# Another order of VectorE's work around a gated delta recurrence, and one weight subtraction moved from GpSimd to VectorE

## What was changed

In `decays` VectorE makes beta, the decay logits and the gates first, with the low parts of the x rows in two lots (four rows while ScalarE makes the softplus, four after the gates) and those of the context last. In a step, `low_qz(new + 1, 0)` moves from after the third tap of v's convolution to before its first, and `low_qz(new + 1, 1)` from right after the norm columns to behind head `old`'s last chunk and the output norm. ScalarE's rounding of the next q and z block moves ahead of its draining of v. The low part of head 2's k and v block is made by VectorE at the end of step 1, instead of by GpSimd after it has solved head 0.

```diff
@@ GpSimd, gdn
                     nc.gpsimd.tensor_copy(W2, W.rearrange("p j i -> p i j")).then_inc(solved, 1)
                     pool.wait_ge(solved, h + 1)
-                    if h + 2 <= GH:
+                    if 0 < h <= GH - 2:
                         low_kv(h + 2)
@@ ScalarE, gdn
+                        high_qz(new + 1)
                         projected("v", new, 2, SEQ)
-                        high_qz(new + 1)
                         projected("vc", new, 2, CTX)
@@ VectorE, decays
+            def low_rows(ks):
+                for k in ks:
+                    dve.wait_ge(xg_hi_set, k + 1)
+                    signal(tt_(xn_r[:, k, :], xn[:, k, :], x_hi_g[:, k, :], ALU.subtract), xg_lo_set)
+
             def decays(_):
                 signal(nc.vector.memset(pb, 0.0), conv2_done)
                 t = full(aux, aux_full)
                 b = bank(t, True)
-                for k in range(DT):
-                    dve.wait_ge(xg_hi_set, k + 1)
-                    signal(tt_(xn_r[:, k, :], xn[:, k, :], x_hi_g[:, k, :], ALU.subtract), xg_lo_set)
-                for j, (ks, v) in enumerate(hc_parts):
-                    dve.wait_ge(hc_hi_set, j + 1)
-                    signal(tt_(hc_lo[:, ks, :], hc[:, ks, :], v, ALU.subtract), hc_lo_set)
                 for c in range(CH):
...
                 signal(stt(s_, u, -1.0, u, ALU.mult, ALU.min), gate_set)
+                low_rows(range(4))
                 dve.wait_ge(soft_set, 1)
                 step(stt(s_, u, 0.0, s_, ALU.max, ALU.add))
                 for c in range(CH):
...
                     step(ins) if c < CH - 1 else signal(ins, gate_set)
+                low_rows(range(4, DT))
+                for j, (ks, v) in enumerate(hc_parts):
+                    dve.wait_ge(hc_hi_set, j + 1)
+                    signal(tt_(hc_lo[:, ks, :], hc[:, ks, :], v, ALU.subtract), hc_lo_set)
@@ VectorE, gdn, one step
                         tr(old, 3)
                         sn(old, 3)
+                    if new < GH:
+                        low_qz(new + 1, 0)
                     conv(new, 2, (0,))
...
                     conv(new, 2, (2,))
-                    if new < GH:
-                        low_qz(new + 1, 0)
...
                         signal(ins, col_set)
-                    if new < GH:
-                        low_qz(new + 1, 1)
                     if live:
                         tr(old, 5)
...
+                    if new < GH:
+                        low_qz(new + 1, 1)
                     before(new, 0)
                     before(new, 1)
                     after(new, 0)
                     before(new, 2)
                     after(new, 1)
+                    if new == 1:
+                        dve.wait_ge(kv_hi_set, 3)
+                        signal(tt_(ring_r[:, B_RAW, 0:2 * DT * P], ring[:, B_RAW, 0:2 * DT * P], ring_r[:, B_HIGH, 0:2 * DT * P],
+                                   ALU.subtract), kv_lo_set)
```

## The program it belongs to

```python
h  = modulate(rms(x, norm_attn), ...)          # 512 x 1024
hc = modulate(rms(ctx, norm_attn), ...)        # 256 x 1024
q, k, v, z, beta_logit, decay_logit = split(h @ w_in)     # 8 heads of 128; the same of hc
q, k, v = silu(conv5(...)); q, k = l2norm(q), l2norm(k)
beta = sigmoid(beta_logit); g = -exp(a_log) * softplus(decay_logit + dt_bias)
# per head and direction, 6 chunks of 128 (2 of ctx, 4 of x): a unit triangular system is solved, then
for chunk in chunks:
    v_new = u - w @ s;  o = q_dec @ s + qk @ v_new;  s = s * g_last + k_dec.T @ v_new
y = rms(o) * norm * silu(z)
```

## The kernel as it stood

| | us |
|---|---|
| median of 3 runs | 4273.75 (4262.18 to 4285.06) |
| the profiled execution, and its span | 4275.11, 4273.3 |
| PE, DVE, ACT, POOL busy | 3979.9, 2269.3, 1311.8, 1578.0 |

### Profiler output for the unedited kernel

One profiled execution on the slowest core, in us unless ns is written; L12 is line 12 of the kernel. 1 busy time (PEld: TensorE's weight loads), 2 busy tenths in 40 slices (PEclk: granted clock), 3 DMA queues, 4 the chain that ended last, 5 costly groups with the idle time before them and its releaser, 6 DMA issues.

```text
span 4273.3 us, 50376 instructions
## 1 busy us (share of the span) xinstructions
PE 3979.9 (93%) x20030; PEld 3206.5 (75%) x20030; DVE 2269.3 (53%) x3216; ACT 1311.8 (31%) x1774; POOL 1578.0 (37%) x862
## 2 busy tenths in 40 slices
PE   7997999989999999999979998878898899899999
PEld 6756888777888888876568887767777666787887
DVE  6598525475514451575985245556775448414322
ACT  3332222355222322233322223423332225423221
POOL 3312444311444244433124442467676000243443
PEclk9998999999999899999989998889899789999999
DMA  6211232311232223222013321111112122222232
GB/s 187 90 40 50 109 113 80 112 40 70 84 119 84 87 80 122 88 75 99 30 50 127 113 87 48 44 43 52 39 46 64 52 90 73 75 91 82 90 109 73
DMA packets 101226, 342.56 MB, mean 80 GB/s; under 512 B 44416, under 2 KB 47616, under 8 KB 72320
## 3 DMA queue, kind: packets, MB, share of 16 engines
q1 hardware_dynamic: 85520, 293.78, 19.9%
q10 hardware_dynamic: 15472, 45.56, 3.5%
HBM read 322.00 MB, written 17.30 MB: 79 GB/s over the span
## 4 chain that ended last, share of the span: by engine, by line
PE 76%; DVE 14%; issue 3%; POOL 3%; ACT 3%; DMA 1%; SPq 0%; DVEq 0%; ACTq 0%; POOLq 0%
PE bank L1049 18%; PE bank L1050 18%; PE bank L1051 18%; PE bank L1257 2%; PE bank L1552 1%; PE bank L1554 1%; PE bank L1553 1%; DVE work L3181 1%; PE bank L1282 1%; POOL tab L880 1%; PE bank L1803 1%; POOL tab L878 1%; PE bank L1247 1%; PE bank L1872 1%; PE bank L1832 1%
## 5 line engine op out<-in xcount | busy, mean ns | idle before, releaser
L898 POOL TENSOR_TENSOR w_lo<-ring,w_hi 128x2048 fp32r<-128x2048 f32 (+2 forms) x200 | 776.5, 3883 | 1130.0 <-ACT w_hi L2012 1101.3
L1049 PE MATMUL bank<-x_hi,w_hi 128*128 128x512 f32 x1584 | 617.4, 390 | 3.9 <-POOL w_lo L898 3.9
L1051 PE MATMUL bank<-x_hi,w_lo 128*128 128x512 f32 x1584 | 616.4, 389 | 0.0
L1050 PE MATMUL bank<-x_lo,w_hi 128*128 128x512 f32 x1584 | 616.2, 389 | 0.0
L2012 ACT ACTIVATE w_hi<-ring 128x2048 fp32r<-128x2048 f32 (+2 forms) x200 | 322.1, 1611 | 712.8 <-PE bank L1051 711.8
L1049 PE MATMUL bank<-h_hi,w_hi 128*128 128x512 f32 x960 | 373.9, 389 | 0.4
L1050 PE MATMUL bank<-h_lo,w_hi 128*128 128x512 f32 x960 | 373.5, 389 | 0.0
L1051 PE MATMUL bank<-h_hi,w_lo 128*128 128x512 f32 x960 | 373.5, 389 | 0.0
L1049 PEld LDWEIGHTS bank<-x_hi,w_hi 128*128 128x128 f32 x1584 | 297.4, 188 | 66.9 <-POOL w_lo L898 5.2
L1051 PEld LDWEIGHTS bank<-x_hi,w_lo 128*128 128x128 f32 x1584 | 297.3, 188 | 62.0
L1050 PEld LDWEIGHTS bank<-x_lo,w_hi 128*128 128x128 f32 x1584 | 297.4, 188 | 61.0
(11 more groups left out here) (555 smaller groups left out, 8318.9 us busy)
## 6 DMA issues: line engine op xcount, KB each, us to landing
ring<-stream SPq DMA_DIRECT2D x194, 1024.0 KB, 4.8
ring<-stream SPq DMA_DIRECT2D x64, 704.0 KB, 4.0
ring<-stream SPq DMA_DIRECT2D x36, 512.0 KB, 3.4
ring<-stream ACTq DMA_DIRECT2D x17, 1024.0 KB, 4.9
xn<-first_mods SPq DMA_DIRECT2D x8, 1024.0 KB, 6.8
x<-x_keep ACTq DMA_DIRECT2D x3, 2048.0 KB, 8.7
ring<-stream SPq DMA_DIRECT2D x4, 1088.0 KB, 5.8
bias_rows<-work ACTq DMA_DIRECT2D x1, 4096.0 KB, 45.9
```

The lines of the kernel that those rows point to most:

```text
L898: nc.gpsimd.tensor_tensor(w_lo[:, j % 2, 0:cols], ring[:, places[k], 0:cols], w_hi[:, j % 2, 0:cols], ALU.subtract).then_inc(wlo_set, 1)
L1049: mm(b[:], hi[:, at + k, :], rhs_hi, start=(k == 0), stop=False)
L1050: mm(b[:], hi[:, at + k, :], rhs_lo[:, k, :], start=False, stop=False)
L1051: ins = mm(b[:], lo[:, at + k, :], rhs_hi, start=False, stop=(k == kt - 1))
```

## Forecast, written ahead of the run

TensorE was taken to set the pace, busy 61.4 us of a 70 us step, so only its waits could be won: 5 + 6 + 2.5 + 3 = 16.5 us, giving 4257 us, between 4243 and 4272.

## Timing with the edit

Change in run time: +0.37%.

The kernel after the change took 4292.75 us (median of 10 runs, 4282.23 to 4298.01) against 4275.86 us for the kernel before on the same chip: a ratio of 1.0037, 95% interval 1.0022 to 1.0053, so slower by 17 us. The profiled execution took 4294.46 us, its span is 4292.7 us.

The account below looks back on a forecast made before the run.

Parts of the forecast that it names:

- The gates ahead of the low rows: In `decays`, gates made first: about half of TensorE's 9.5 us wait is won, 5 us.
- The wait for the low half of q and z in the first steps: TensorE's 8.7 us wait for `low_qz` in two steps: it counts in step 0, 2 to 3 us won.
- The third head's low keys on VectorE: Head 2's k and v: TensorE projects during the solve, then waits for solved blocks; 6 us won of an 11.3 us wait.
- The later steps: VectorE's two halves move to points where it waits for TensorE anyway: 0.5 us a step, 3 us won.
- strongest way to the other side: Second half ahead of the differences adds 1.3 us a step in 8 steps, slow first steps return little: 4277 us.

## Afterwards

### Why the prediction was wrong

It forecast 4257 us, faster by 17 us; measured were 4292.75 us, slower by 17.

**The main cause.** VectorE's second low half of the next head's q and z (128x1024, both inputs in SBUF) was moved to the moment when GpSimd runs its own subtraction of 128x2048, 4.5 to 4.8 us in one instruction. VectorE's instruction is done only about 1.1 us after GpSimd's has ended, roughly the 1.2 us that it takes alone: the half takes 5.40 us instead of 1.23, or the output product just ahead of it takes 4.1 to 4.7 us instead of 0.7. Behind it stand the operations on the decay differences, which empty the PSUM bank that TensorE needs for the first products of the next step. In the step between the blocks of heads 4 and 5 TensorE's wait there grew from 2.0 to 8.0 us, and then the clock stood at 0.50 for 5 us where it had been 1.00. A step took about 79 us instead of 72 to 74 (one of 78.6 in the kernel before). With only this half put back the kernel took 4264.4 us; with only this half moved in the kernel before it took 4302.9 us against 4277.8; and with VectorE's order as changed but GpSimd's subtraction held until the half was done, 4263.0 us. Against the kernel with the half put back, the moved half costs 6.6 us in a middle step, more than the 4.2 us that VectorE loses: 4.5 us of it are TensorE's longer wait, and 1.3 us its longer busy time with the same products, at a mean granted clock of 0.89 against 0.93.

**The gates ahead of the low rows: right.** The gates are made ahead of the low parts of the activations; the prediction said that half of the 9.5 us wait would come back, 5 us. Head 0's first product of k started at 2668.25 us instead of 2674.30: 6.05 us.

**The wait for the low half of q and z in the first steps: too small.** The prediction gave 2 to 3 us for an earlier first half. GpSimd's solve of head 0 began 11.6 us earlier, 5.6 of them beyond the gates' 6.05; the wait itself fell from 8.7 to 0.3 us. That the 5.6 us come from this wait is argued from the times, not shown by a run.

**The third head's low keys on VectorE: too large.** The prediction gave 6 us for making head 2's low part of k and v on VectorE. GpSimd's solve of head 0, counted from the start of its first copy to the start of its last, took 49.9 us instead of 48.0, and from there to TensorE's products on it were 11.2 us instead of 14.1: 2.9 us won there, about 1 us net. These two hold in every run: 49.9 to 50.2 and 11.2 to 11.3 us in the four kernels that have this move, 47.6 to 48.0 and 14.1 to 14.4 us in the two that don't. The 11.3 us wait for GpSimd's subtraction became one of 15.5 us for the solved blocks, since TensorE came to it with k's products already made. In all the start of the recurrence gave 6.05 + 5.56 - 1.87 + 2.89 = 12.6 us, of the 13.5 us forecast. That this sum is so near is luck: one of its terms was less than half of what the traces show, another about six times as much. The change without the moved half was 13.4 us faster than the kernel before.

**The later steps: the step that failed.** It said that the two halves move to points where VectorE waits for TensorE anyway, worth 0.5 us a step, 3 us in all. Instead the second half's move cost some 30 us: the kernel took 4292.8 us with it and, in another session, 4264.4 without. VectorE did wait there, but for 0.73 us in the step looked at, less than the half's 1.2; and it asked only what VectorE's and TensorE's rows show at that point, not GpSimd's. The prediction's strongest way to the other side named the right place, the decay differences ahead of TensorE's next products, but priced the half at the 1.3 us that it takes elsewhere: 4277 us. The figure that was missing could be had from the kernel before: its 128x1024 subtraction for the low part of the context rows, ahead of the recurrence, took 5.50 us (from 2651.99 us) beside a GpSimd instruction of 4.97 us,

```profile
2651.45 4.97 POOL L855 TENSOR_TENSOR ring_r<-ring,ring_r 128x2048 fp32r<-128x2048 f32 x1 [8.06 <-ACT ring_r L2339]
```

and 1.23 us after the change, when it ran 5 us behind the end of GpSimd's:

```profile
2660.86 1.23 DVE L3136 TENSOR_TENSOR work_r<-work,tab_r 128x1024 fp32r<-128x1024 f32 x1
```

The row of 5.50 us was read as time that the low parts take, and not as a collision. In one step of the kernel before the output product too took 4.78 us (3007.02 us), with GpSimd's subtraction starting at 3006.74, and that step was the one of 78.6 us: the collision was there already, now and then, and the change put VectorE's 2 us of exposed work in a row where GpSimd starts in every step.

The rule is in the Trainium skill, page "SBUF — State Buffer". Its section "Who interferes with whom" says that a VectorE instruction with two SBUF inputs contends with a GpSimd instruction that reads SBUF; its section "SBUF: two separate sides" says that whichever is first holds the shared port pair for its whole instruction, and the other is blocked, with no split of bandwidth. The traces agree: 5.40 us beside one instruction of 4.83 us, at most 1.64 us beside eight short ones. The operations with a PSUM input kept their 0.74 us for two all through GpSimd's 4.54 us.

What stays open: the output product was not moved by itself, so how the loss divides between it and the half in each step isn't known. Nor were the gates, the earlier first half and the third head's low keys tried alone; their sizes are read from the traces.

### What to carry to other kernels

Before an operation of VectorE with two SBUF inputs is moved, look at GpSimd's timeline at its new place, not only at VectorE's idle time: its price is the rest of the GpSimd instruction that it meets, here 4.2 us on top of 1.2, and where TensorE waits behind it the step can lose more (here 6.6 us in the mean of five). Where the two must meet, let GpSimd start behind it, lay the GpSimd instruction beside VectorE operations that read PSUM, or cut it into pieces (here that gave back some 22 us of the 30, at 6.8 us of GpSimd instead of 4.5). An instruction of VectorE whose length differs between places of one trace is the sign to look for.

### What the runs showed that was not expected

- Both engines kept meeting at the same point. GpSimd's solve takes 45.6 to 47.5 us in the middle steps of both kernels, so its subtraction follows the step's own pace and falls on the same stretch of VectorE's order again and again. With the half moved out of the solve's time the solve of the step shown was shorter (45.8 instead of 47.4 us), and the subtraction started 59.2 us into the step instead of 61.2, closer to the output product (1.5 us behind its start instead of 2.9). The runs show that the move itself shortens the solve: in the five middle steps it takes 45.6 to 45.8 us after the change and 46.8 to 47.2 with the half alone put back, and 45.9 to 46.2 with the half alone moved against 46.9 to 47.5 before.
- Eight pieces of 256 columns took GpSimd 6.82 us with VectorE's operations in between, against 4.5 to 4.8 us in one instruction.
